# A token shift by copies between partitions in place of difference matmuls, with the preparation around it reordered

### What is the reference?

```python
def _rwkv7_branch(cols, mu, w0, w2, a0, a2, g2, k_k, k_a, r_k, gn_gain):
    prev = jnp.pad(cols[:, :-1], ((0, 0), (1, 0), (0, 0)))
    cols = cols + (prev - cols) * mu
    r, k, v, xw, xa, xg = jnp.split(cols, ...)
    w_pre = -jax.nn.softplus(-(w0 + jnp.tanh(xw) @ w2)) - 0.5
    decay = jnp.exp(-jnp.exp(w_pre))
    a = jax.nn.sigmoid(a0 + xa @ a2)
    g = jax.nn.sigmoid(xg) @ g2
    kk = hd(k * k_k)
    kk = kk / jnp.maximum(jnp.sqrt(jnp.sum(kk * kk, axis=-1, keepdims=True)), 1e-12)
    k = k * (1.0 + (a - 1.0) * k_a)
    y = _rwkv7_scan(r_h, hd(decay), k_h, v_h, -kk, kk * a_h)
    ...

def first_block(x, ...):
    for l in range(DEPTH):                       # 2
        h = _rmsnorm(x, mix_norm[l])
        proj = (h @ w_in[l]).astype(jnp.float32)
        ret_c, fox_c, rwkv_c, gate_c = jnp.split(proj, splits, axis=-1)
        y_ret = _retention_branch(ret_c, ret_gn[l])
        y_fox = _fox_branch(fox_c, fox_f_bias[l], fox_q_norm[l], fox_k_norm[l])
        y_rwkv = _rwkv7_branch(rwkv_c, rwkv_mu[l], ...)
        ...
```

### What was edited?

The matmuls with `dshift` and `carry` go. The sync engine's queue copies `rw` to `previous`, one partition further down, in three copies ahead of the load of group 7, and VectorE writes the zero row; then VectorE subtracts, multiplies by `mu` and adds over both token tiles at once. Groups 7 to 10 move one place forward in the orders of TensorE, ScalarE and VectorE, and the quarters of the fill are dealt out anew.

```diff
-        rs_d = sig("rw_diff", 4)
+        rs_z = sig("rw_first_row", 1)
+        rs_d = sig("rw_previous_in", 3, 16)
         rs_u = sig("rw_shifted", 1)
...
+        previous = carve(0, 2048)[0].rearrange("p (t c) -> p t c", t=NT)
...
+                    if n == 7:
+
+                        sp.wait_ge(*g_out.after(l, 4))
+                        sp.wait_ge(*rs_z.after(l, 1))
+                        for a, b in ((16, P), (1, 16)):
+                            sp.dma_start(previous[a:b], rw[a - 1:b - 1]).then_inc(rs_d.sem, 16)
+                        sp.dma_start(previous[0:1, 1], rw[P - 1:P, 0]).then_inc(rs_d.sem, 16)
                     free = [g_full.after(l, n - 3)] if n >= 4 else [ffn_before(l, n)] if l else []
                     load(ring_in, free, SLOT1[n], ring[:, SLOT1[n], :], tile(w_in[ll, n]))
...
-            def rw_difference(l):
-
-                pe.wait_ge(*g_out.after(l, 4))
-                pe.wait_ge(consts_in.sem, 16)
-                pe.wait_ge(*norms.spread_out.after(2 * l, 1))
-                pe.wait_ge(*f_out.after(l, 1))
-                for t in range(NT):
-                    for half in range(2):
-                        o, c = bank[4 + 2 * t + half][:], slice(half * 512, half * 512 + 512)
-                        last = mm(o, tab["dshift"], rw[:, t, c], start=True, stop=t == 0)
-                        if t == 1:
-                            last = mm(o, tab["carry"], rw[:, 0, c], start=False, stop=True)
-                        last.then_inc(rs_d.sem, 1)
...
                 spread_roots(2 * l)
                 group(l, 3)
                 group(l, 4)
-                rw_difference(l)
                 group(l, 5)
                 group(l, 6)
+                group(l, 7)
                 rw_lora_transposes(l)
-                group(l, 7)
+                group(l, 8)
                 rw_lora_products(l)
-                group(l, 8)
+                group(l, 9)
                 rw_decay_sums(l)
-                group(l, 9)
+                group(l, 10)
                 ret_transposes(l)
-                group(l, 10)
+                fill(l, 0, 1)
                 ret_scores(l)
-                fill(l, 0, 2)
+                fill(l, 1, 3)
                 ret_out(l)
                 fox_cumsum(l)
-                fill(l, 2, 4)
+                fill(l, 3, 5)
                 fox_transposes(l)
-                fill(l, 4, 6)
+                fill(l, 5, 6)
                 scores, weigh, values = attention(
...
+                group(l, 5)
                 act.wait_ge(*rs_u.after(l, 1))
                 f(rows4(lo)[:, :, 0:HD], rw[:, :, 3 * W4:3 * W4 + HD], ACT.Tanh)
                 f(rows4(lo)[:, :, HD:2 * HD], rw[:, :, 3 * W4 + HD:3 * W4 + 2 * HD], ACT.Copy)
                 f(rows4(lo)[:, :, 2 * HD:W4], rw[:, :, 3 * W4 + 2 * HD:4 * W4], ACT.Tanh, scale=0.5).then_inc(rl_e.sem, 1)
-                group(l, 5)
                 group(l, 6)
+                group(l, 7)
...
-                group(l, 7)
+                group(l, 8)
...
-                group(l, 8)
+                group(l, 9)
...
-                group(l, 9)
+                group(l, 10)
...
-                group(l, 10)
                 group(l, 11)
                 for a in range(2):
...
                 diagonal(2 * l)
                 in_split(l, 3, in_hi, in_lo)
                 spread(2 * l)
+                dve.wait_ge(*f_full.after(l, 1))
+                dve.wait_ge(*x_saved.after(l, 1))
+                nc.vector.memset(previous[0:1, 0], 0.0).then_inc(rs_z.sem, 1)
                 in_split(l, 4, in_hi, in_lo)
                 in_split(l, 5, in_hi, in_lo)
...
                 in_split(l, 6, in_hi, in_lo)
-                dve.wait_ge(*x_saved.after(l, 1))
                 dve.wait_ge(*mu_in.after(l, 1))
-                tmp = [lo, w_ex, w_t1, w_t2]
-                for i in range(4):
-                    dve.wait_ge(*rs_d.after(l, i + 1))
-                    tt(tmp[i], bank[4 + i][:], w_mu[:, (i % 2) * 512:(i % 2 + 1) * 512], ALU.mult)
-                fence()
-                for i in range(4):
-                    c = rw[:, i // 2, (i % 2) * 512:(i % 2 + 1) * 512]
-                    last = tt(c, c, tmp[i], ALU.add)
+                dve.wait_ge(*rs_d.after(l, 3))
+                tt(previous, previous, rw, ALU.subtract)
+                in_split(l, 7, in_hi, in_lo)
+                fence()
+                tt(previous, previous, put(w_mu, 1, NT), ALU.mult)
+                fence()
+                last = tt(rw, rw, previous, ALU.add)
                 last.then_inc(rs_u.sem, 1)
                 fence()
...
                 tt(rows4(w_kk), k_, put(v1("k_k"), 1, NT), ALU.mult)
                 fence()
                 w8 = st[:, 48:56]
-                head_sums(w_t1.rearrange("p (g c) -> p g c", c=HD), w_kk.rearrange("p (g c) -> p g c", c=HD), w8)
-                fence()
-                ts(w8, w8, 1e-24, None, ALU.max).then_inc(rk_ss.sem, 1)
-
+                tt(w_t1, w_kk, w_kk, ALU.mult)
                 dve.wait_ge(*rl_e.after(l, 1))
                 xg = rows4(lo)[:, :, 2 * HD:W4]
                 ts(xg, xg, 0.5, 0.5, ALU.mult, ALU.add).then_inc(rl_s.sem, 1)
-                in_split(l, 7, in_hi, in_lo)
+                fence()
+                red(w8, w_t1.rearrange("p (g c) -> p g c", c=HD), AX.X, ALU.add)
+                fence()
+                ts(w8, w8, 1e-24, None, ALU.max).then_inc(rk_ss.sem, 1)
+                in_split(l, 8, in_hi, in_lo)
...
                 tt(kk8, kk8, put(st[:, 56:64], 2, HD), ALU.mult)
-                in_split(l, 8, in_hi, in_lo)
+                in_split(l, 9, in_hi, in_lo)
...
-                in_split(l, 9, in_hi, in_lo)
+                in_split(l, 10, in_hi, in_lo)
...
                 dve.wait_ge(*rw_cum.after(l, 1))
                 tt(w_t1, bank[5][:], w_lw, ALU.subtract).then_inc(rw_cx.sem, 1)
-                in_split(l, 10, in_hi, in_lo)
+                in_split(l, 11, in_hi, in_lo)
                 dve.wait_ge(*rw_fc.after(l, 1))
...
-                in_split(l, 11, in_hi, in_lo)
                 dve.wait_ge(*g_out.after(l, 10))
                 fq = rf[:, :, FOX0:FOX0 + 2 * W4]
                 head_sums(heads(rows4(f_n)), heads(fq), st[:, 0:16].rearrange("p (t h) -> p t h", t=NT)).then_inc(fox_ss.sem, 1)
```

More of the change, by code:

```diff
@@ L77, in constant_tables @@
     t["ones"] = np.ones((P, P))
-    t["dshift"] = (j == i[None] - 1) * 1.0 - (j == i[None])
-    t["carry"] = (j == P - 1) * (i[None] == 0) * 1.0
     t["tri"] = (j <= i[None]) * 1.0
```

### What does the profiler show before the change?

One profiled execution on the slowest core, in us unless ns is written; L12 is line 12 of the kernel. 1 busy time (PEld: TensorE's weight loads), 2 busy tenths in 40 slices (PEclk: granted clock), 3 DMA queues, 4 the chain that ended last, 5 costly groups with the idle time before them and its releaser, 6 DMA issues. The chain is left out here.

```text
span 1287.6 us, 19716 instructions
## 1 busy us (share of the span) xinstructions
PE 1234.9 (96%) x8384; PEld 1129.9 (88%) x8384; DVE 753.5 (59%) x940; ACT 495.6 (38%) x690; POOL 65.0 (5%) x69
## 2 busy tenths in 40 slices
PE   4999899999999999998999999999999999899995
PEld 3789899989999999788999989999998778788784
DVE  4486446464655556586357464655567755576554
ACT  3355332112433335364232113333344654355532
POOL 1002001000000000002001000000000200011000
PEclk9999799999999999999799999999999999899998
DMA  7542121344444445332121435444434524253320
GB/s 289 220 161 102 66 99 66 125 170 195 175 182 170 168 188 199 144 138 99 66 99 66 183 112 197 196 195 192 170 127 171 194 99 168 94 203 129 100 97 33
DMA packets 27313, 188.25 MB, mean 146 GB/s; under 512 B 3440, under 2 KB 4336, under 8 KB 5360
## 3 DMA queue, kind: packets, MB, share of 16 engines
q1 hardware_dynamic: 25664, 175.89, 36.8%
q10 hardware_dynamic: 1440, 8.55, 1.7%
q0 software_dynamic: 144, 2.89, 0.6%
HBM read 182.07 MB, written 5.24 MB: 145 GB/s over the span
## 5 line engine op out<-in xcount | busy, mean ns | idle before, releaser
L633 PE MATMUL bank<-in_low,h_high 128*128 128x512 f32 x352 | 138.9, 395 | 0.0
L1688 DVE TENSOR_TENSOR in_low<-ring,in_high 128x2048 fp32r<-128x2048 f32 x48 | 110.0, 2296 | 48.9 <-ACT in_high L1303 48.9
L633 PE MATMUL bank<-in_high,h_high 128*128 128x512 f32 x288 | 118.1, 410 | 19.2 <-DVE in_low L1688 18.4
L979 PE MATMUL bank<-h_high,gate_split 128*128 128x256 f32 x704 | 129.2, 281 | 0.2
L979 PE MATMUL bank<-h_high,up_split 128*128 128x256 f32 x704 | 128.8, 281 | 0.0
L658 PE MATMUL bank<-h_high,in_high 128*128 128x256 f32 x384 | 120.3, 313 | 0.5 <-DVE in_low L1688 0.5
L995 PE MATMUL bank<-act_split,down_split 128*128 128x256 f32 x960 | 118.2, 283 | 0.0
L1303 ACT ACTIVATE in_high<-ring 128x2048 fp32r<-128x2048 f32 x48 | 91.3, 1909 | 67.1 <-PE bank L633 66.6
L995 PEld LDWEIGHTS bank<-act_split,down_split 128*128 128x128 f32 x960 | 116.4, 192 | 0.0
L633 PE MATMUL bank<-in_high,x_low 128*128 128x512 f32 x288 | 114.0, 396 | 0.0
L658 PE MATMUL bank<-x_low,in_high 128*128 128x256 f32 x384 | 113.0, 294 | 0.0
(11 more groups left out here) (317 smaller groups left out, 2491.0 us busy)
## 6 DMA issues: line engine op xcount, KB each, us to landing
ring<-w_in_dram SPq DMA_DIRECT2D x72, 1024.0 KB, 4.8
ring<-w_gate_up_dram SPq DMA_DIRECT2D x44, 1024.0 KB, 7.9
ring<-w_down_dram SPq DMA_DIRECT2D x22, 1024.0 KB, 4.8
ring<-w_out_dram SPq DMA_DIRECT2D x16, 1024.0 KB, 6.0
ring<-p_all_dram SPq DMA_DIRECT2D x6, 1024.0 KB, 4.8
x_kept<-scratch ACTq DMA_DIRECT2D x4, 1024.0 KB, 4.2
x<-x_kept ACTq DMA_DIRECT2D x4, 1024.0 KB, 7.4
table<-tables_dram POOLq DMA_DIRECT2D x1, 2818.0 KB, 12.6
```

The lines of the kernel that those rows point to most:

```text
L633: last = mm(bank[(n - n % 2 + t) % 4][:], a, b, start=c == 0 and i == 0, stop=c == KT - 1 and i == 2)
L979: last = mm(bank[2 * half + part][:, f * S:(f + 1) * S], a, b, start=k == 0 and i == 0, stop=k == KT - 1 and i == 2)
L1688: tt(in_low[n % 4][:], ring[:, n % 4, :].rearrange("p (k n) -> p k n", k=KT), in_high[n % 2][:].bitcast(F32), ALU.subtract).then_inc(low.s ...
```

### What were the times without the change?

| what | us |
|---|---|
| time, median of 3 | 1284.38 |
| the profiled execution's own time | 1289.41 |
| its span | 1287.6 |
| TensorE (PE) busy | 1234.9 (96%) |
| VectorE (DVE) busy | 753.5 (59%) |
| ScalarE (ACT) busy | 495.6 (38%) |
| granted TensorE clock, mean | 0.977 of full |
| granted clock, 130 to 150 us | 0.83 |
| granted clock, 150 to 160 us | 0.61 |
| longest wait of TensorE, 100 to 230 us (at line 770) | 3.9 |
| one load of the input weights, 1,024 KB, issue to landing | 4.8 |
| PE busy in 40 to 50, 50 to 60, ... 90 to 100 us | 10.0 each |

### What was expected?

TensorE was taken to bound the kernel from 40 to 112 us; each layer loses 7.5 to 10.5 us in waits and gains 5.2, so two layers run 4 to 10 us longer: 1289 us, range 1278 to 1299 us.

### Faster or slower?

New time over old: 1.0149, so slower.

The kernel after takes 1307.74 us (median of four runs, 1302.97 to 1308.89), the kernel before 1284.26 us beside it; the recorded ratio of the runs is 1.0149, with a 95% interval of 1.0098 to 1.0199 (the two medians alone give 1.018). The change makes the kernel slower, and the time lies outside the predicted range. Over all 44 runs of the kernel before that were made for the experiments its median is 1291.88 us (1279.74 to 1296.32), so three of the four runs beside the result (1284.0 to 1284.4 us) were at the quick end, and 16 us is a fairer size of the loss than 23; the interval alone leaves some 13 to 26 us.

What follows compares the result with a forecast made beforehand.

Steps and rivals of the forecast that it cites:

- The matmuls' 5.2 us per layer: TensorE, 54.29 to 59.60 us: with the difference matmuls gone, each layer saves about 5.2 us.
- The wait at quarter 4 of the fill: TensorE at quarter 4: 3.6 us of waiting for group 12's split, with only one quarter of about 1.5 us covering it.
- The wait at the scores: TensorE at the scores: 1.4 us of waiting, as ScalarE does group 10's split and eviction before the four retention copies.
- The wait around the shift: Group 8: 2.5 us waiting for its split; up to 3 us more as group 7's load queues behind the copy.
- The sum, 4 to 10 us: Whole kernel: each layer loses 7.5 to 10.5 us and gains 5.2, so two layers come out 4 to 10 us longer.
- the sentence on the slower side: Strongest way to slower: the waits also let TensorE's clock fall, giving 1302 us; chance 0.17 for slower by over 1%.

### Why was the prediction wrong: right waits, no price for the clock?

The prediction was 1289 us with a range of 1278 to 1299 us, and 17% for slower by over 1%. Measured were 1307.7 us, about 16 us over the median of 44 runs of the kernel before (1291.9 us).

**Main cause.** It is the waits of the new order, not the copies themselves. With the new orders and the old shift by matmuls, without a copy, the kernel took 1303.8 us; with the copies kept and the waits of the order taken away it took 1287.6 us, no slower than the kernel before. In the kernel after the orders and the longer shift put 17.3 us of waits ahead of TensorE over both layers (0.5 us before), against 10.4 us of matmuls removed. At the full clock (span times mean granted clock) that is 5 us: 1262.9 against 1257.8 us. The other 10 us are the shortfall, the span times the missing part of the clock, which grew from 32.9 to 43.1 us. The greatest single wait is that for the low part of group 12's weights, which VectorE makes, 3.5 us in each layer; with that one split moved up by a few lines on VectorE, and nothing else, the kernel took 1290.3 us.

**The matmuls' 5.2 us per layer: right.** With the copies kept and the order mended at all three places the full-clock time was 6.5 us under the kernel before; 10.4 us less the 4.2 us of waits that were left beyond those of before is 6.2.

**The wait at quarter 4 of the fill (the gates' groups, done in quarters between small steps; quarter 4 is the first that needs the low part of group 12), put at 3.6 us: right.** It measured 3.51 us in each layer. One quarter of fill stands over a VectorE chain of 5.6 us where two quarters and the transposes stood. The new dealing of the quarters alone, put into the kernel before, raised the full-clock time by 6.8 us for two layers.

**The wait at the scores, behind ScalarE's split, eviction and four copies, put at 1.4 us: right.** It measured 1.46 us in layer 1.

**The wait around the shift, put at 2.5 us and up to 3 us more: right as a sum, 3.4 us in layer 1 and 3.9 us in layer 2.** It came in three pieces, at group 7 (0.3 us in layer 1), the LoRA transposes (0.8 us) and group 8 (2.3 us). The load for group 7 did queue behind the copies, as I said: it was issued at 56.6 us (at 49.7 us with the copies put behind it), and ScalarE waited 4.9 us for it. What I did not name is ScalarE's part: its split of group 8 stood behind its wait for the shifted columns, which ended 7.3 us later than before. With both of these mended, and VectorE's split of group 8 put right behind the shift, the waits at groups 7 and 8 were gone; no run mended one of them alone.

**The sum, 4 to 10 us: right for the full clock, wrong for the time.** Its terms add up to 4.6 to 10.6 us, and 5.1 us was measured at the full clock. The step that failed is that I gave TensorE's clock no term: it stood only in the sentence on the slower side, at 1302 us and a small chance, as if the waits might leave the clock alone. The row I cited for it, a clock of 0.61 from 150 to 160 us behind a wait of 3.9 us, was in the kernel before already, and I read it wrongly: that wait ended at 132.5 us, and behind it the clock was at its lower level and back at 1.00 from 140 us on, ahead of the stretch at 0.61:

```profile
132.00:138.00 6.00, 5.53 (x26) 5.53 (x27) 0.17 (x1) 2.54 (x9) 0.00 (x0) 0.50 0.00 0
140.00:150.00 10.00, 9.24 (x81) 9.03 (x79) 4.57 (x4) 5.59 (x9) 0.00 (x0) 1.00 0.43 152
150.00:160.00 10.00, 9.54 (x35) 8.27 (x36) 5.75 (x9) 0.41 (x1) 0.00 (x0) 0.61 0.02 10
```

These rows give start and end, length, busy time of PE, PEld, VectorE, ScalarE and POOL, then the clock, the DMA share and GB/s. The kernel after has such stretches in places that had none. In its profiled run the clock was 0.86 from 65 to 90 us, 0.91 from 110 to 130 us and 0.93 from 540 to 610 us, all 1.00 before; by (1 - clock) times the length that is 3.5 + 1.8 + 4.9 us, all in stretches with new waits. The sum was also put on the wrong start: 1284.4 us was the quick end of the kernel before, and 1289 us the low end of the sum on top of it. From the median of 44 runs the same sum gives 1296 to 1302 us, and 1307.7 us lies still above.

**The range: too narrow.** The kernel before alone ran from 1279.7 to 1296.3 us, at clocks of 0.986 and 0.972, so a range of 21 us left little for the change. Before the prediction I could see 1284.1 to 1293.1 us in three runs and should have read that as the clock's share.

**What stays open.** Why the shortfall is 40 us or more in two kernels (the kernel after, and the one with only the order around the shift mended) and 26 to 35 us in the others. It doesn't follow the sum of the waits: the same wait at quarter 4, put into the kernel before, came with a smaller shortfall (26.5 us) than the kernel before's 32.9. In its profiled run the clock fell behind the new wait (0.83 from 110 to 130 us), but from 130 to 180 us, in the attention that the change leaves alone, it had 0.97 and so 7 us less of shortfall than the kernel before with 0.83; the kernel after with the split of group 12 moved up has 0.97 there too, the kernel after 0.83. So a part of the time depends on where later slow stretches fall, and no run shows what decides that. Of the 17 us that the moved split of group 12 won, 3 us lie at the full clock and the rest in this part, and the kernel after was run only four times, never beside the mended ones. The cause of the 5 us at the full clock is shown; that of the 10 us at the lower clock is shown only as a size.

### What carries over to other kernels?

When work is taken from the engine that sets the pace, lay the other engines' chains against the orders that are left: whatever stood over a chain before (here two quarters and a set of transposes over 5.6 us on VectorE) must still stand over it. Look for a wait of the helper engine that can hold the work earlier; VectorE sat idle for 2.5 us right ahead of the chain whose last member TensorE was waiting for, and one moved line took the loss away (1307.7 to 1290.3 us, of which 3 us lie at the full clock and the rest in the shortfall). And split times into span times mean granted clock and the rest before comparing kernels: the first part repeated within 2 to 4 us here, where the times scattered by up to 17 us, and it closed against the sum of waits and removed work to within 2 us in every kernel.

### What did the runs show of the hardware?

The same program's time moved by 16.6 us from run to run with the granted clock, 1279.74 us at 0.986 and 1296.32 us at 0.972, while the product of span and clock stayed within 4 us. In the rows shown, the groups' 512-column matmuls in steady work start 0.227 us apart at the full clock of 2.4 GHz and 0.427 us apart at 1.2 GHz. The Trainium skill's page "TensorE: Matmul & The Clock Gate", in its Part 1 ("Wait — 56ns, not 53.3ns?"), gives 426.7 ns and 215.7 ns for back-to-back matmuls of 512 columns; at the lower level the trace agrees, at the full clock this kernel's spacing is 11 ns longer than the page's. The same page ("What's actually happening") says that the number of slow matmuls at a kernel's start varies from run to run; the mean clock of this whole program varies too (0.972 to 0.986). The page puts the cost of that ramp under 1% of a typical span; here, with stretches at the lower clock in the middle of the program, the shortfall is 17.9 to 44.4 us of some 1290 us, 1.4 to 3.4%.

A copy between partitions of 896 KB took 5.4 us from issue to landing on the queue that carries the weight loads, about as long as a load of 1,024 KB (4.9 us). Its issues were not free for the queue: from the first of the three to the load behind them 3.8 us passed.
